# Slot tables filled in the mix stage and expert rows scattered by pick and token, in an encoder layer with a mixture of experts

## The chip, the cores and the metric

The kernel runs on one core of one Trainium2 chip. The metric is the device time of one execution in microseconds (us), the median of several. All of the arithmetic is float32. Engines go by the names of the profile: PE (TensorE matmuls), PEld (its weight loads), DVE (VectorE), ACT (ScalarE), POOL (GpSimd), SP (SyncE, which here only issues DMAs).

## The reference

One encoder layer for 1024 tokens of width 1024: an input projection, a bidirectional state space scan and latent attention side by side, an output projection with layer norm that gives `x1`, and a mixture of experts with a second layer norm. The change touches what comes after the attention:

```python
x1 = _layer_norm(DEEPNORM_ALPHA * x + mix, ln1_g, ln1_b)
scores = sigmoid(x1 @ w_router)                  # 64 experts in 8 groups
# best 4 groups by their two best scores, then the best 6 experts in them
top_w = top_w / (top_w.sum(-1, keepdims=True) + 1e-20) * ROUTED_SCALE
# each expert's tokens are gathered in blocks of 128 rows
hb = silu(xb @ we_gate[e]) * (xb @ we_up[e])     # 1024 -> 256
y  = (hb @ we_down[e]) * wrow[:, None]           # 256 -> 1024
routed[token] += y                               # 6 rows for each token
shared = (silu(x1 @ ws_gate) * (x1 @ ws_up)) @ ws_down
out = _layer_norm(DEEPNORM_ALPHA * x1 + routed + shared, ln2_g, ln2_b)
```

An expert with more than 128 tokens has further blocks of 128 ("over" blocks). Each expert's weights are three matrices of 1 MiB each. 6144 rows (1024 tokens by 6 picks) are real; a block whose expert has fewer than 128 tokens has empty slots.

## The kernel before

Stages follow each other with a barrier between: `project`, `attention`, `s5_scan`, `s5_gate`, `mix_norm_route`, `dispatch`, `moe_experts`, `combine`. Each engine runs its own list in program order and waits on semaphores. An indirect DMA is issued by POOL, which builds its descriptors; SP and ACT issue plain DMAs. The last four stages matter here.

**Mix (`mix_norm_route`).** Eight tiles t of 128 tokens. PE: `turn_x(t)` (transposes of x1), `mix(t + 2)` (32 matmuls of 512 columns), `rank(t - 1)` (each token's place in the queue of each expert), `route(t)` (router logits). DVE: `norm(t + 1)`, `keep_rank(t - 1)`, `route(t)`, which is some 25 short instructions chained by waits. In the last two tiles PE also does half of the shared expert's gate and up matmuls (`shared_gate_up`, L1005). SP writes 24 MiB of zeros to `y_d` for over blocks and each tile of x1 to `x1_d`.

**Dispatch.** DVE counts over blocks and works out, for each token and pick, the slot (expert times 128 plus rank, or a slot in an over block) from `rank` and `counts` (L1332 to L1358). POOL scatters token numbers to the table `slot_tok_d` with 48 indirect DMAs of 4 byte rows (L1379). SP loads the table back once all have landed (L1393), PE turns it (L1412), and DVE writes `block_tok` (L1370), from which gathers take their indices. Beside it PE does the other half of the shared gate and up, and the shared down matmuls, which DVE adds to `k.x` (L1368). ACT loads the weights of the first three experts.

**Experts (`moe_experts`).** 64 main blocks, one for each expert, then the over blocks (here one). Buffers for gathered rows (`xg`), for their transpose (`xgT`) and for the result (`y`) are double, weights lie in a ring of four. For block e:

- POOL `gather(e)`: wait for `turn_x(e - 2)`, copy of four index columns (L1485), four indirect DMAs of 128 rows of 1 KiB (L1489).
- DVE, step i: `turn_x(i + 2)` (L1614, waits for gather i + 2), `hidden(i + 1)` (L1619, L1621), `keep_y(i)` (L1631, the right half of the result out of PSUM), `keep_hT(i + 1)` (L1625).
- PE, step i: `gate_up(i + 1)` (L1516), `down(i)` (L1536), `turn_h(i + 1)` (L1524, waits for `hidden(i + 1)`).
- ACT: sigmoid (L1572), the left half of `keep_y` (L1578), then the write of all 128 rows to `y_d` (L1581).
- SP: weights of block e after `gate_up(e - 4)` and `down(e - 4)` (L1014 to L1016).

**Combine.** POOL gathers, for each tile and pick, 128 rows of 4 KiB from `y_d` by slot (48 indirect DMAs, L1710). PE adds four picks with a diagonal matrix that holds the router weights (ACT makes it, L1735), DVE adds the other two (L1755), adds PE's sum, and does the layer norm (L1758 to L1770). SP writes the tile.

## Time and profile before

| | us |
|---|---|
| median of 3 runs | 1889.31 (1889.1 to 1889.86) |
| profiled execution, its own time | 1872.73 |
| its span, first to last instruction | 1870.9 |
| PE busy, share of the span | 1620.8 (87%) |
| DVE busy | 911.0 (49%) |
| POOL busy | 355.8 (19%) |

The mean granted TensorE clock is 0.914 of full speed. Busy time says how much of the span an engine worked; where an engine is busy all the time it may set the pace, and where it is idle the trace names what ended the wait. Times in rows are counted from the first instruction.

### The profile page before, as it was taken

To read this page: it belongs to the slowest core of one execution; us is meant where nothing else is said; L and a number is where in the kernel's file an instruction comes from. 1 tells how busy PE (TensorE), PEld (TensorE's weight loads), DVE (VectorE), ACT (ScalarE), POOL (GpSimd) and SP (SyncE) were. 2 spreads that over 40 slices of the span, in tenths; PEclk is the share of its full clock that TensorE was granted. 3 is DMA by queue.
4 is the path that set the end of the run, shared out by engine and by line. 5 is a ranking of instruction groups with operands and counts; after the bars stand their busy time and mean duration, and the time that the engine had idled before them with its cause. 6 is when DMAs were issued, how large, how long until landed. Compare 5 with 4: busy or idle time off the path is not lost. (4 is left out here: it accounts for less than half of the span.)

```text
span 1870.9 us, 18631 instructions
## 1 busy us (share of the span) xinstructions
PE 1620.8 (87%) x6004; PEld 929.7 (50%) x6004; DVE 911.0 (49%) x1664; ACT 342.8 (18%) x616; POOL 355.8 (19%) x425
## 2 busy tenths in 40 slices
PE   7989999999665664699989299999999999999775
PEld 4556777777564554245544144444444444444232
DVE  1553444445698884537866133333333333333168
ACT  1303443443412330112200000010100000010010
POOL 0000000000000000000006543333434343343073
PEclk9988999999866666799989699999999999999988
DMA  8010000000411113695008269999999999999296
GB/s 223 12 41 4 4 4 5 5 0 1 42 16 22 19 15 62 230 372 241 35 15 201 97 252 400 401 398 396 395 407 399 394 396 406 397 395 398 104 377 274
DMA packets 117211, 367.34 MB, mean 196 GB/s; under 512 B 38594, under 2 KB 55090, under 8 KB 92210
## 3 DMA queue, kind: packets, MB, share of 16 engines
q1 hardware_dynamic: 84434, 264.00, 39.0%
q0 software_dynamic: 20928, 59.29, 8.1%
q10 hardware_dynamic: 11808, 43.53, 6.6%
q8 instruction: 23, 0.38, 0.1%
q14 instruction: 18, 0.15, 0.0%
HBM read 292.76 MB, written 71.91 MB: 195 GB/s over the span
## 5 line engine op out<-in xcount | busy, mean ns | idle before, releaser
L1516 PE MATMUL moe_p_gu<-ring_gu,moe_xgT 128*128 128x512 f32 x784 | 348.4, 598 | 18.9 <-DVE moe_xgT L1614 18.9
L1489 POOL DMA_INDIRECT moe_xg<-x_d,moe_idx x260 | 247.2, 951 | 114.4 <-issue 63.2
L1516 PEld LDWEIGHTS moe_p_gu<-ring_gu,moe_xgT 128*128 128x128 f32 x784 | 146.9, 192 | 186.4 <-issue 171.1
L1379 POOL DMA_INDIRECT slot_tok_d<-all_const,all_dest_i x48 | 46.5, 970 | 1003.9 <-DVE all_dest_i L1358 989.6
L1536 PE MATMUL moe_p_y<-ring_dn,moe_hT 128*128 128x512 f32 x392 | 176.3, 592 | 0.8 <-DVE moe_hT L1625 0.8
L1619 DVE TENSOR_TENSOR moe_gs<-moe_sig,moe_p_gu 128x256 f32<-128x256 f32 x65 | 27.4, 421 | 303.4 <-ACT moe_sig L1572 303.4
L1614 DVE STREAM_TRANSPOSE moe_xgT<-moe_xg 128x1024 f32<-128x1024 f32 x65 | 131.2, 2020 | 13.0 <-DMA moe_xg<-x_d,moe_idx 11.9
L1572 ACT ACTIVATE moe_sig<-moe_p_gu 128x256 f32<-128x256 f32 x65 | 25.0, 384 | 600.3 <-PE moe_p_gu L1516 600.3
L583 PEld LDWEIGHTS att_p_o<-att_v,att_prT 128*128 128x128 f32 x1024 | 120.4, 192 | 19.5 <-issue 17.6
L583 PE MATMUL att_p_o<-att_v,att_prT 128*128 128x64 f32 x1024 | 123.7, 274 | 1.5 <-DVE att_prT L660 1.5
L530 PE MATMUL att_p_s<-latents_kT,att_qT 96*128 96x512 f32 x256 | 123.6, 607 | 0.0
L646 DVE TENSOR_REDUCE att_nmax<-att_p_s 128x1 f32<-128x1024 f32 x64 | 78.4, 1225 | 92.7 <-PE att_p_s L530 92.4
L1536 PEld LDWEIGHTS moe_p_y<-ring_dn,moe_hT 128*128 128x128 f32 x392 | 74.4, 190 | 94.2 <-issue 94.2
L1631 DVE COPY moe_y<-moe_p_y 128x512 f32<-128x512 f32 x65 | 45.0, 692 | 145.6 <-PE moe_p_y L1536 145.6
L1516 PE MATMUL moe_p_gu<-moe_gu,moe_xgT 128*128 128x512 f32 x256 | 112.5, 592 | 0.0
L753 PE MATMUL ssm_p_v<-ssm_U,ssm_w_in 128*128 x256 | 56.4, 414 | 45.4 <-DVE ssm_gsn L860 31.3
L1724 PE MATMUL comb_p_sum<-comb_yb,comb_diag 128*128 128x512 f32 x128 | 58.7, 613 | 25.0 <-DMA comb_yb<-y_d,all_dest_i 25.0
L753 PEld LDWEIGHTS ssm_p_v<-ssm_U,ssm_w_in 128*128 128x128 f32 x256 | 53.3, 320 | 49.9 <-DVE ssm_gsn L860 34.2
L1516 PEld LDWEIGHTS moe_p_gu<-moe_gu,moe_xgT 128*128 128x128 f32 x256 | 47.5, 191 | 53.6 <-issue 53.6
L616 ACT ACTIVATE att_pr<-att_p_s,att_bias 128x1024 f32<-128x1024 f32 x64 | 71.0, 1110 | 3.1 <-DVE att_bias L647 3.1
L1485 POOL COPY moe_idx<-ring_block_tok 128x4 int32 (+1 forms) x65 | 12.1, 185 | 299.4 <-DVE moe_xgT L1614 291.3
L569 PE MATMUL att_p_t<-all_const,att_pr 128*128 128x128 f32 x512 | 66.9, 274 | 0.0
(319 smaller groups left out, 2178.5 us busy)
## 6 DMA issues: line engine op xcount, KB each, us to landing
ring_gu<-in_we_gate_dram SPq DMA_DIRECT2D x46, 1024.0 KB, 7.9
ring_gu<-in_we_up_dram SPq DMA_DIRECT2D x46, 1024.0 KB, 11.2
ring_dn<-in_we_down_dram SPq DMA_DIRECT2D x46, 1024.0 KB, 13.8
y_d<-moe_y ACTq DMA_DIRECT2D x65, 512.0 KB, 9.3
y_d<-mix_zeros SPq DMA_DIRECT2D x1, 24576.0 KB, 66.2
moe_gu<-in_we_gate_dram SPq DMA_DIRECT2D x16, 1024.0 KB, 8.0
moe_gu<-in_we_up_dram SPq DMA_DIRECT2D x16, 1024.0 KB, 11.3
moe_dn<-in_we_down_dram SPq DMA_DIRECT2D x16, 1024.0 KB, 13.8
```

What stands on the lines that cost most here:

```text
L530: last = nc.tensor.matmul(p_s[:, t % 2, half * 512:(half + 1) * 512], qT[:, u, t * P:(t + 1) * P], kT[:, u, half * 512:(half + 1) * 512], ...
L569: last = nc.tensor.transpose(p_t[:, j, :], pr[:, t % 2, j * P:(j + 1) * P], k.ident)
L583: last = nc.tensor.matmul(p_o[:, 0:DV], prT[:, t % 2, j, :], v[:, u, j, :], start=(j == 0), stop=(j == T - 1))
L616: nc.scalar.activation(pr[:, t % 2, :], p_s[:, t % 2, :], ACT.Exp, bias=bias[:, t % 2:t % 2 + 1], scale=SCALE, accum_out=total[:, t % 4:t ...
L646: ch.link(nc.vector.tensor_reduce(nmax[:, t % 2:t % 2 + 1], p_s[:, t % 2, :], AX.X, ALU.max, negate=True))
L753: last = nc.tensor.matmul(p_v[:, x % 2, part, r, :], w_in[:, gd, part * N:part * N + P], U[:, bass.ds(b * GB + half * 4 + r, 1), :].rearra ...
L1379: nc.gpsimd.indirect_dma_start(k.slot_tok_d[:, :], bass.IndirectOffsetOnAxis(ap=k.dest[:, t * TOP_K + q:t * TOP_K + q + 1], axis=0), k.tok ...
L1489: nc.gpsimd.indirect_dma_start(xg[:, u, g, :], None, x1_quarters, bass.IndirectOffsetOnAxis(ap=idx[:, u, g:g + 1], axis=0)).then_inc(xg_in ...
L1516: last = nc.tensor.matmul(p_gu[:, u, :], xgT[:, u, kk, :], k.moe_gu[v][:, :, kk * F:(kk + 1) * F], start=(kk == 0), stop=(kk == KD - 1))
L1536: last = nc.tensor.matmul(p_y[:, half * 512:(half + 1) * 512], hT[:, u, kk, :], k.moe_dn[v][:, kk * D + half * 512:kk * D + (half + 1) * 512],
L1614: nc.vector.transpose(xgT[:, u].rearrange("p k (g i) -> p g k i", g=NQ), xg[:, u].rearrange("p g (j k) -> p g k j", k=KD)).then_inc(x_turn ...
L1724: last = nc.tensor.matmul(p_sum[:, t % 2, cols], diag[:, t % 2, q, :], yb[:, n % NB, cols], start=(q == 0), stop=(q == PE_K - 1))
```

## The change

- **Mix** takes over the tables. DVE's `place(t - 1)` turns ranks into slots as soon as a tile is ranked (slot = level times 8192 plus expert times 128 plus rank within the level), POOL scatters entries of 12 bytes (token, pick row, router weight) to `slot_d`, which SP has filled with out of range values. After the last tile SP loads the 64 main blocks' part of the table, POOL gathers that of the over blocks, PE turns it, DVE writes `block_tok`, `block_dst` and `block_w`. The b1 addition of `norm` goes to POOL (`shift`), the copy of x1T to ACT alone, and all four parts of the shared gate and up are done here. The zeros are gone.
- **Dispatch** is gone. The shared down matmuls and their additions stand ahead of the experts, and SP loads the first four experts' weights when that stage starts.
- **Experts**: `y` is scaled by the router weight as it leaves PSUM. POOL scatters its rows to `pick_d` (row = pick times 1024 plus token) in place of ACT's write. Gathers and scatters skip rows whose index is out of range. Gathers copy three index sets instead of one.
- **Combine** reads `pick_d` with one plain 3 MiB load for each tile; PE adds with the identity; ACT does the normalization and POOL the b2 addition.

The core of the diff, cut:

```diff
@@ mix_norm_route
+            for part in range(BLOCKS // P):
+                sp.dma_start(k.slot_d[part * P * P:(part + 1) * P * P, :].rearrange("(b s) o -> b (s o)", s=P),
+                             blank[:, :, :].rearrange("p s o -> p (s o)")).then_inc(blank_d, 16)
...
+            sp.wait_ge(scattered, 16 * T * TOP_K)
+            sp.dma_start(entries[OVER:COLS, :, :].rearrange("b s o -> b (s o)"),
+                         k.slot_d[0:N_EXPERTS * P, :].rearrange("(b s) o -> b (s o)", s=P)).then_inc(main_in, 16)
...
+            for t in range(T):
+                if t + 1 < T:
+                    shift(t + 1)
+                if t:
+                    scatter(t - 1)
...
+            shared(2)
             pe.wait_ge(rank_read, T - 1)
             rank(T - 1)
...
+            def place(t):
                 dve.wait_ge(ranked, t + 1)
+                nc.vector.tensor_tensor(hots[:, :, :], hot[:, :, :], p_rank.unsqueeze(1).to_broadcast([P, TOP_K, N_EXPERTS]),
+                                        ALU.mult).then_inc(rank_read, 1)
...
@@ moe_experts
+            def gather(n, col, u, c, free=None):
+                if free is not None:
+                    pool.wait_ge(x_turned, free)
+                nc.gpsimd.tensor_copy(dst[:, c, :], k.block_dst[:, bass.ds(col, 1)]).then_inc(idx_done, 1)
+                nc.gpsimd.tensor_copy(wgt[:, c, :], k.block_w[:, bass.ds(col, 1)]).then_inc(idx_done, 1)
+                nc.gpsimd.tensor_copy(idx[:, u, :], k.block_tok[:, bass.ds(col, 1), :].rearrange("p b g -> p (b g)")).then_inc(idx_done, 1)
+                pool.wait_ge(idx_done, n * 3 + 3)
                 pool.sem_inc(idx_seen, 1)
                 for g in range(NQ):
                     nc.gpsimd.indirect_dma_start(xg[:, u, g, :], None, x1_quarters,
+                                                 bass.IndirectOffsetOnAxis(ap=idx[:, u, g:g + 1], axis=0),
+                                                 bounds_check=NQ * SEQ - 1, oob_is_err=False).then_inc(xg_in[u], 16)
+            def scatter(n, u, c, first=False):
+                pool.wait_ge(y_act, n + 1)
+                pool.wait_ge(y_dve, n + 1)
+                if not first:
+                    pool.wait_ge(y_out, n * 16)
+                pool.sem_inc(y_taken, 1)
+                nc.gpsimd.indirect_dma_start(k.pick_d[:, :], bass.IndirectOffsetOnAxis(ap=dst[:, c, :], axis=0),
+                                             y[:, u, :], None, bounds_check=TOP_K * SEQ - 1,
+                                             oob_is_err=False).then_inc(y_out, 16)
...
+            gather(2, OVER + 2, 0, 2, free=1)
+            scatter(0, 0, 0, first=True)
+            gather(3, OVER + 3, 1, 3, free=2)
+            scatter(1, 1, 1)
+            with pool.Fori(0, E // 4 - 1) as ee:
+                for v in range(4):
+                    e = ee * 4 + v
+                    gather(e + 4, ee * 4 + (OVER + 4 + v), v % 2, v, free=e + 3)
+                    scatter(e + 2, v % 2, (v + 2) % 4)
...
@@ combine
+            picks = k.pick_d.rearrange("(q n) d -> n q d", q=TOP_K)
             for t in range(T):
+                if t >= NB:
+                    sp.wait_ge(summed, t - NB + 1)
+                    sp.wait_ge(x_sum, t - NB + 1)
+                sp.dma_start(yb[:, t % NB, :, :], picks[t * P:(t + 1) * P]).then_inc(y_in[t % NB], 16)
```

`NB` is 4 here, `OVER` 48. The order of DVE's, PE's and SP's steps in the loop over experts is not changed.

## Rows read from the trace of the kernel before

**Rows 1.** Windows: stretch, us, busy PE PEld DVE ACT POOL, PEclk, DMA share, GB/s.

```profile
1304.40:1314.90 10.50, 10.50 (x29) 4.77 (x28) 3.80 (x5) 0.98 (x2) 3.99 (x5) 1.00 1.01 413
1779.00:1871.00 92.00, 58.68 (x128) 24.43 (x128) 70.46 (x88) 12.37 (x41) 49.72 (x48) 0.87 0.83 331
798.00:932.40 134.40, 133.71 (x450) 71.19 (x451) 84.44 (x249) 25.75 (x38) 0.00 (x0) 0.98 0.56 223
...
980.40:1058.80 78.40, 57.88 (x132) 25.46 (x132) 34.74 (x75) 1.19 (x2) 46.54 (x48) 0.87 0.54 125
```

**Rows 2.** Groups by line, 1110 to 1740 us: busy, mean ns | idle before.

```profile
L1516 PE MATMUL moe_p_gu<-ring_gu,moe_xgT 128*128 128x512 f32 x720 | 316.4, 592 | 0.0
...
L1614 DVE STREAM_TRANSPOSE moe_xgT<-moe_xg 128x1024 f32<-128x1024 f32 x59 | 119.3, 2021 | 0.0
```

**Rows 3.** Timeline of one expert block: start us, us, engine, line, operation.

```profile
1304.47 7.03 PE L1516 MATMUL moe_p_gu<-ring_gu,moe_xgT 128*128 128x512 f32 x16
1304.53 0.69 DVE L1631 COPY moe_y<-moe_p_y 128x512 f32<-128x512 f32 x1 [2.23 <-PE moe_p_y L1536]
...
1305.47 2.02 DVE L1614 STREAM_TRANSPOSE moe_xgT<-moe_xg 128x1024 f32<-128x1024 f32 x1
...
1307.66 0.18 POOL L1485 COPY moe_idx<-ring_block_tok 128x4 int32 x1 [4.93 <-DVE moe_xgT L1614]
...
1308.63 0.97 POOL L1489 DMA_INDIRECT moe_xg<-x_d,moe_idx  x1 [0.79 <-POOL moe_idx L1485]
...
1311.95 0.42 DVE L1619 TENSOR_TENSOR moe_gs<-moe_sig,moe_p_gu 128x256 f32<-128x256 f32 x1 [4.46 <-ACT moe_sig L1572]
...
1312.40 0.95 POOL L1489 DMA_INDIRECT moe_xg<-x_d,moe_idx  x1 [0.30 <-issue]
1312.41 0.42 DVE L1621 TENSOR_TENSOR moe_h<-moe_gs,moe_p_gu 128x256 f32<-128x256 f32 x1
...
1314.97 0.69 DVE L1631 COPY moe_y<-moe_p_y 128x512 f32<-128x512 f32 x1 [2.14 <-PE moe_p_y L1536]
```

**Rows 4.** Landing of gathers issued at 1063.73, 1066.94, 1069.44; steady median.

```profile
DMA to landing us min/median/max: 6.7/6.7/6.7
...
DMA to landing us min/median/max: 4.0/4.0/4.0
...
DMA to landing us min/median/max: 2.8/2.8/2.8
...
moe_xg<-x_d,moe_idx POOLq DMA_INDIRECT x235, 6.3
```

**Rows 5.** Timeline, dispatch stage: index cast, then the waiting scatter.

```profile
988.93 0.17 DVE L1358 CAST all_dest_i<-disp_dest 128x6 int32<-128x6 f32 x1
...
989.98 1.18 POOL L1379 DMA_INDIRECT slot_tok_d<-all_const,all_dest_i  x1 [989.55 <-DVE all_dest_i L1358]
```

**Rows 6.** Timeline, end of dispatch and start of the experts.

```profile
1049.89 0.96 POOL L1379 DMA_INDIRECT slot_tok_d<-all_const,all_dest_i  x1 [0.30 <-issue]
1052.02 2.60 SPq L1393 DMA_DIRECT2D disp_toks<-slot_tok_d  x4
...
1057.59 1.00 DVE L1370 TENSOR_SCALAR ring_block_tok<-disp_p_t,all_const 128x448 int32<-128x448 f32 x1 [19.57 <-PE disp_p_t L1412]
1058.86 0.35 SPq L1014 DMA_DIRECT2D moe_gu<-in_we_gate_dram  x1
...
1072.56 7.78 PE L1516 MATMUL moe_p_gu<-ring_gu,moe_xgT 128*128 128x512 f32 x13 [15.02 <-DVE moe_xgT L1614]
```

**Rows 7.** Timeline, end of mix: shared expert on PE, routing on DVE.

```profile
963.01 13.95 PE L1005 MATMUL mix_p_m<-shared_x1T,shared_gu 128*128 128x512 f32 x32
...
963.47 0.23 DVE L1228 TENSOR_TENSOR mix_choice<-mix_score,mix_r_bias 128x64 f32<-128x64 f32 x1 [2.34 <-ACT mix_score L1196]
...
970.62 0.22 DVE L1274 TENSOR_TENSOR mix_seen<-mix_seen,mix_member 128x64 f32<-128x64 f32 x1
```

**Rows 8.** Windows, one stretch of combine, columns as in the first group.

```profile
1810.00:1820.00 10.00, 7.11 (x16) 2.96 (x16) 9.35 (x13) 1.37 (x5) 7.86 (x8) 1.00 1.03 413
```

More of the change, by code:

```diff
@@ L1170, in _ @@
             pe.wait_ge(rank_read, T)
-            pe.wait_ge(member_done, T + 1)
             nc.tensor.matmul(p_rank, k.ones, seen[:, T % 2, :], start=True, stop=True).then_inc(ranked, 1)
+            shared(3)
+            pe.wait_ge(main_in, 16)
+            pe.wait_ge(over_in, 16)
+            for c in range(2):
+                nc.tensor.transpose(p_x[:, NQ + c, 0:COLS], entries[:, :, 1 + c], k.ident[0:COLS, 0:COLS])
+            pe.wait_ge(spread_done, 1)
+            for g in range(NQ):
+                last = nc.tensor.transpose(p_x[:, g, 0:COLS], spread[:, g, :, :].rearrange("b q i -> b (q i)"), k.ident[0:COLS, 0:COLS])
+            last.then_inc(table_turned, 1)
         @block.scalar
@@ L1196, in _ @@
                 nc.scalar.activation(score[:, t % 2, :], p_log, ACT.Sigmoid).then_inc(score_done, 1)
[L1197 to L1199 removed]
+                if t + 2 >= T:
+                    gate(t + 2 - T)
+            gate(2)
+            gate(3)
         @block.vector
@@ new lines, in _ @@
+                if t == T - 1:
+                    dve.sem_inc(member_done, 1)
+                    hidden(0)
+            hidden(1)
+            place(T - 1)
+            dve.wait_ge(ranked, T + 1)
+            ch.link(nc.vector.tensor_scalar(over[:, :], p_rank, float(P), None, ALU.is_gt))
+            for m in range(2, LEVELS):
+                ch.link(nc.vector.scalar_tensor_tensor(over[:, :], p_rank, float(P * m), over[:, :], ALU.is_gt, ALU.add))
+            ch.link(nc.vector.tensor_tensor_scan(over_end[:, :], k.ones[:, 0:N_EXPERTS], over[:, :], 0.0, ALU.mult, ALU.add))
@@ L1461, in _ @@
         def _(sp):
-            for e in range(EARLY, RING):
+            for e in range(RING):
                 load_expert(sp, k, e, e)
@@ new lines, in _ @@
+            gather(E, 0, 0, 0, free=E - 1)
+            scatter(E - 2, 0, 2)
+            scatter(E - 1, 1, 3)
+            n_over = pool.value_load(k.n_over[0:1, 0:1], min_val=0, max_val=OVER)
+            with pool.If(n_over > 0):
+                scatter(E, 0, 0)
+            for j in range(1, 4):
+                with pool.If(n_over > j):
+                    gather(E + j, j, j % 2, j, free=E + j - 1)
+                    scatter(E + j, j % 2, j)
+            with pool.Fori(1, OVER // 4) as round_, pool.If(n_over > round_ * 4):
+                for v in range(4):
+                    j = round_ * 4 + v
@@ L1504, in _ @@
                     with pool.If(n_over > j):
-                        pool.wait_ge(x_turned, j + (E - 1))
-                        gather(j + E, u)
+                        gather(j + E, j, v % 2, v, free=j + (E - 1))
+                        scatter(j + E, v % 2, v)
+            pool.wait_ge(y_out, n_over * 16 + 16 * E)
+            pool.sem_inc(all_out, 1)
         @block.tensor
@@ L1545, in step @@
                 turn_h(n, c + 1)
+            for n in range(2 * T):
+                t, cols = n // 2, slice(n % 2 * 512, (n % 2 + 1) * 512)
+                if n >= 2:
+                    pe.wait_ge(s_read, n - 1)
+                for f in range(KF):
+                    last = nc.tensor.matmul(p_s[:, n % 2, :], k.s_hT[:, f, t * P:(t + 1) * P], k.ws_dn[:, f, cols],
+                                            start=(f == 0), stop=(f == KF - 1))
+                last.then_inc(s_done, 1)
             gate_up(0, 0)
@@ L1745, in _ @@
+            normalize(T - 1)
+            for t in range(T - 3, T):
+                send(t)
         @block.vector
@@ L1809, in build @@
                 mix_norm_route(nc, k)
-        with ExitStack() as experts:
-            sb, _, sem = makers(nc, experts, "ring", k.held)
-            k.moe_gu = [sb(f"gu{e}", [P, 2, KD * F], f32) for e in range(EARLY)]
-            k.moe_dn = [sb(f"dn{e}", [P, KF * D], f32) for e in range(EARLY)]
-            k.block_tok = sb("block_tok", [P, N_EXPERTS + OVER, NQ], i32)
-            k.gu_in = [sem(f"gu_in{e}") for e in range(RING)]
-            k.dn_in = [sem(f"dn_in{e}") for e in range(RING)]
-            dispatch(nc, k)
-            shared.close()
-            moe_experts(nc, k)
+        moe_experts(nc, k)
+        shared.close()
         combine(nc, k)
```

575 lines of the change are left out of this document (262 added, 313 removed).

## The prediction

> **What bounds the kernel now.** I first cut the span into stages and read for each which engine works all the time. In the mix stage's regular part PE is busy 133.7 of 134.4 us, DVE 84.4 [rows 1]: PE sets its pace. The dispatch stage lasts 78.4 us, of which PE works 57.9 and POOL 46.5 [rows 1]; it is a chain, not a full engine. The expert stage, from 1072.6 to some 1772 us, is the largest. The groups by line show that no matmul there waited for anything, and that DVE's transpose never waited for its gather either (idle before: 0.0 for both) [rows 2]. In one block DMA moves 413 GB/s beside it [rows 1], but since PE never waits, bytes are not what it lacks. One block in the timeline shows the order: keep_y's right half at 1304.53 and again at 1314.97, so a period of 10.5 us; PE's gate_up takes 7.03 of it, down and turn_h the rest [rows 3]. Combine takes 92 us, DVE busy for 70.5 of them [rows 1].
>
> The row to keep in mind is POOL's. Its index copy starts at 1307.66, right after the transpose (1305.47 + 2.02) freed the buffer, and its fourth gather starts at 1312.40 [rows 3]. The rows it fetches are transposed two periods after 1305.47, at about 1326.4. A gather thus has some 19 us and needs about 11. That slack is what makes the waits zero.
>
> **The change, the experts.** Skipped slots save (8320 - 6144) rows of 4 KiB, read and written: 17.8 MB, 43 us of DMA at 413 GB/s [rows 1]. It is worth nothing while PE never waits [rows 2]. What matters is POOL's order: gather(n - 1), scatter(n - 3), gather(n). scatter(n - 3) waits for DVE's keep_y(n - 3), and gather(n) stands behind it on POOL, though its buffer has been free for a period. DVE's order is keep_y(n - 3), keep_hT(n - 2), turn_x(n), hidden(n - 1), keep_y(n - 2). So gather(n) starts about when turn_x(n) is already due. DVE stands in turn_x(n), with hidden(n - 1) and keep_y(n - 2) behind it; PE's turn_h(n - 1) waits for hidden(n - 1), and scatter(n - 2) for keep_y(n - 2). That closes a loop from one keep_y to the next, and its length is the new period. From the end of keep_y(n - 3):
>
> - to scatter's start 0.9 (index cast ends 989.10, the scatter that waits for it starts 989.98) [rows 5]
> - scatter's issue 0.95, as a gather's [rows 3]: 1.85
> - three index copies of 0.18, then 0.8 until the first gather starts (1307.84 to 1308.63) [rows 3]: 3.2
> - first to fourth gather start 3.8 (1308.63 to 1312.40) [rows 3]: 7.0
> - landing of the fourth, from its start, 3.0: 10.0
> - turn_x 2.02 and a wake-up of 0.1 [rows 3]: 12.1
> - hidden, 1311.95 to 1312.83 [rows 3]: 13.0
> - keep_y 0.69 [rows 3]: 13.7 us
>
> The landing is the open term. In the steady state it is 6.3 us, with weight loads always in flight. At the stage's start, where a single expert's 3 MiB are loaded from 1058.86 on, gathers that start at 1063.73, 1066.94 and 1069.44 land after 6.7, 4.0 and 2.8 us [rows 4, 6]. In the new loop the weights are issued when down(n - 3) ends, some 3 us ahead of keep_y(n - 3), because DVE comes late to it. The fourth gather then starts 10 us behind them, like the one that took 2.8; I take 3.0 since scatter's rows share the engines. Bounds 2.8 and 6.7.
>
> PE needs 10.5 us of each 13.7 and then waits about 3. A gap may cost clock: after a pause of some 15 us, 13 matmuls took 7.78 us [rows 6] where 16 took 7.03 [rows 3], so about 2 us more. The 3 us of slack cover that.
>
> Gathers 3 to 63 stand in the loop: 61 times (13.7 - 10.5) is +195 us. The first blocks give 1.5 back late, and the last ones, with no transposition ahead of them, are 4.3 early: +192 in all.
>
> The Trainium skill has a rule for one such DMA (DMA: Bandwidth & Descriptors, Anatomy of one DMA, SWDGE path): about 2.0 us plus the bytes at 436 GB/s, an estimate of 2.3 us for 128 KiB. The trace's quietest gathers took 2.8 [rows 4]. By the rule the loop would be 13.0 us and the time some 43 us less; it still speaks against this order.
>
> **Mix and dispatch.** The reference point is the first gate_up, at 1072.56 [rows 6]. Until 932.4 the mix stage keeps PE's pace [rows 1]. What is new beside it is hidden: DVE loses a copy and an addition (about 1.9) and gains place (2.5) in a stage where it had 50 us to spare; POOL's addition has several us until turn_x wants it (its price is in no row; from DVE's 1.2 up to 8 it is covered); six scatters take POOL 7.6 of each tile's 17 us. Then:
>
> - tile 6: turn_x, shared(0) 13.95 [rows 7], rank and route: 950; tile 7 likewise: 968.
> - shared(2) needs a PSUM buffer that DVE frees after place(6) 2.5, route(7) 7.4 (963.47 to 970.84 before) [rows 7] and hidden(0) 1.4: 978. PE idles 10 us, then 14 and 2 for the clock: 994.
> - rank(7) and place(7): 997.5. POOL's six scatters, 1.26 apart, start the last at 1004.7; landed 2.1 later (1049.89 to 1052.02 before) [rows 6]: 1007.
> - table load and over gather 3.3, turning by PE and DVE 3.3, hidden(3) 1.5: 1015. The old dispatch ended at 1058.6 [rows 6].
> - experts: the shared down, 64 matmul passes of 0.44 (7.03 / 16) [rows 3] are 28 us, and turn_x(0) between them costs 1.5: first gate_up at 1044.5. The memset and the first eight gathers are ready by about 1037, also at 6.7 us of landing [rows 4].
>
> That is -28 us. Bounds: -15 if the tail of mix has two more waits of 6 us, -35 if the PE gap closes.
>
> **Combine.** Both kernels read 25.2 MB of rows. One stretch shows DMA at share 1.03 and 413 GB/s [rows 8]; with gains, biases and six written tiles (29.3 MB) the last load lands about 73 us in, as the last gather does. Behind it PE now starts only when the whole tile is there (7.1), then DVE, ACT, DVE, POOL and the write follow: 20 us against some 19. I take +1, from -5 to +7 (POOL's addition at 8).
>
> [...] A token's six rows here lie 4 MiB apart.
>
> **Sum.** 1870.9 - 28 + 192 + 1 = 2035.9 us of span. The profiled execution lasts 1.8 longer than its span, and the median of the runs is 16.6 above it (1889.31 against 1872.73): 2054 us.
>
> **Rivals.**
>
> - *The loop is longer.* If weights and scatters contend to the end, the fourth gather takes 6.7 [rows 4], the loop 17.4: +226, 2280 us. Or PE's clock falls for whole periods: at half speed PE needs 21 us, 7.3 more than the loop; but PE would then be busy throughout, and in busy stretches the granted clock is 0.98 to 1.00 [rows 1, 8]. For both: something above 2190. Against: a slower loop loads less.
> - *Descriptors get cheaper.* 26% of the slots are skipped. If issuing costs by row, five issues shrink by 0.25 each: loop 12.4, 1975 us, inside the range; with a larger fixed saving 1890 to 1965.
> - *The gather is not late (other side).* The loop decides only above the PE period. With -27 elsewhere the change breaks even at 10.94 us, and it is hidden at 10.5. That needs 2.8 to 3.2 us off POOL's part, from keep_y to the fourth gather's start (7.0): skipping would have to cut each of five issues by 0.6. Then 1889.3 - 27, about 1862 us. For it: no row prices an issue with bounds. Against: the scatter of 4 byte rows costs 0.96 like the gather of 1 KiB rows [rows 3, 6], so bytes don't set it.
> - *Combine's pitch.* At half of 413 GB/s the 25.2 MB take 61 us more: 2115 us, inside the range.
>
> **How the numbers follow.** The forecast, a loop of 12.4 to 16, has 0.68; a longer one 0.14; one between break-even and 12.3 0.08; the hidden gather 0.08 (of which 0.01 ends near no change); the pitch 0.02. Predicted 2054 us. The low end takes the landing of 2.8 and cheaper issues (2054 - 12 - 76, about 1965); the high end 2190 leaves the case of 6.7 outside but takes a landing of 5.2. Faster by over 0.2% (what this measurement can tell from no change) 0.07, within it 0.01, slower 0.92.
>
> **What would show it.** Right: DVE's transpose idle for some 9 us before each block, ended by the gather's DMA; POOL's scatter released by DVE's keep_y; turn_h released by hidden; a period near 13.7, with PE idle 2 to 3 us in each; DMA in the stage near 285 GB/s; first gate_up near 1045. Wrong: a period of 10.5 and a transpose that never waits, POOL issues well under 0.7 us, or a granted clock near half in the expert stage.

## The result and the profile after

The changed kernel takes 2100.91 us (median of 4 runs, 2092.57 to 2102.01) against 1889.59 us (median of 4, 1889.1 to 1893.22) of the kernel before on the same chip: the ratio is 1.1104, with a 95% interval from 1.1073 to 1.1136. It is slower by 11%. The profiled execution took 2092.57 us, its span is 2090.8 us, and its mean granted clock is 0.888 where before had 0.914.

The costliest groups of the page: line, engine, operation, tiles and count | busy us, mean ns of one | idle time before them and what ended it.

```profile
L1531 PE MATMUL moe_p_gu<-moe_gu,moe_xgT 128*128 128x512 f32 x1040 | 518.1, 656 | 3.6 <-DVE moe_xgT L1631 3.6
L1631 DVE STREAM_TRANSPOSE moe_xgT<-moe_xg 128x1024 f32<-128x1024 f32 x65 | 131.3, 2019 | 626.6 <-DMA moe_xg<-x_d,moe_idx 625.9
...
L1487 POOL DMA_INDIRECT pick_d<-moe_y,moe_dst x65 | 66.5, 1024 | 467.3 <-issue 413.6
L1539 PE MATMUL moe_p_h<-all_const,moe_h 128*128 128x128 f32 x130 | 37.3, 378 | 154.9 <-DVE moe_h L1638 154.9
```

They answer to [rows 2]. The transposition, which never waited, now waits 626.6 us, before 61 of the 65 blocks for its gather's DMA. PE's idle time stands at `turn_h`, behind DVE's `hidden`. The gate_up matmuls wait for nothing themselves but take 656 ns instead of 592.

One block, timeline with the weight loads of PE left out (start us, us, engine, line, operation):

```profile
1413.19 0.75 DVE L1648 TENSOR_SCALAR moe_y<-moe_p_y,moe_wgt 128x512 f32<-128x512 f32 x1
...
1413.67 7.03 PE L1531 MATMUL moe_p_gu<-moe_gu,moe_xgT 128*128 128x512 f32 x16
...
1414.97 1.02 POOL L1487 DMA_INDIRECT pick_d<-moe_y,moe_dst  x1 [6.26 <-issue]
...
1417.29 1.05 POOL L1476 DMA_INDIRECT moe_xg<-x_d,moe_idx  x1 [0.85 <-POOL moe_idx L1472]
...
1421.26 1.00 POOL L1476 DMA_INDIRECT moe_xg<-x_d,moe_idx  x1 [0.30 <-issue]
...
1424.97 2.00 DVE L1631 STREAM_TRANSPOSE moe_xgT<-moe_xg 128x1024 f32<-128x1024 f32 x1 [10.66 <-DMA moe_xg<-x_d,moe_idx]
...
1427.65 0.74 DVE L1648 TENSOR_SCALAR moe_y<-moe_p_y,moe_wgt 128x512 f32<-128x512 f32 x1
1427.78 0.70 PE L1539 MATMUL moe_p_h<-all_const,moe_h 128*128 128x128 f32 x2 [3.64 <-DVE moe_h L1638]
```

This is the block of [rows 3] again. keep_y ends at 1413.94 and at 1428.39, so this period is 14.45 us instead of 10.5. The profile names no releaser for the scatter here ("issue"), and DVE's keep_y for only 5 of the 65; what ties it to keep_y is its start, 1.02 to 1.04 us behind keep_y in every block from 1110 to 1700 us. So the scatter starts 1.03 us behind keep_y, the fourth gather 7.3 us behind it (7.0 forecast), the transposition 3.7 us after that (3.0 forecast), and keep_y ends 3.4 us after the transposition started. The mean over the 60 periods from 1079.4 to 1934.2 us (starts of transpositions) is 14.25.

Windows (stretch, us, busy PE PEld DVE ACT POOL, PEclk, DMA share, GB/s): mix, the loop over the experts, combine.

```profile
798.00:932.00 134.00, 133.31 (x450) 70.78 (x449) 80.37 (x264) 28.31 (x38) 40.75 (x31) 0.98 0.12 40
...
1110.00:1700.00 590.00, 489.66 (x1077) 212.89 (x1078) 157.34 (x208) 43.99 (x82) 227.65 (x333) 0.90 0.73 274
...
1992.00:2091.00 99.00, 58.96 (x128) 24.77 (x128) 67.32 (x80) 12.83 (x17) 23.21 (x8) 0.81 0.78 308
```

The mix stage keeps PE's pace as before [rows 1]. In the loop PE is busy 83% of the time, the granted clock is 0.90, and DMA moves 274 GB/s where it moved 413 [rows 1]. Timeline from the last scatters of mix to the first expert block:

```profile
994.65 0.96 POOL L1119 DMA_INDIRECT slot_d<-all_entry,all_dest_i  x1 [20.60 <-DVE all_dest_i L1331]
...
998.86 0.32 SPq L1099 DMA_DIRECT2D expert_d<-mix_where_i  x1
...
1000.97 0.96 POOL L1119 DMA_INDIRECT slot_d<-all_entry,all_dest_i  x1 [0.30 <-issue]
1007.14 0.30 SPq L1101 DMA_DIRECT2D all_over_expert<-expert_d  x1
1008.89 0.58 SPq L1103 DMA_DIRECT2D mix_entries<-slot_d  x1
1009.69 0.89 POOL L1133 DMA_INDIRECT mix_entries<-slot_d,mix_where_i  x1 [7.76 <-DMA slot_d<-all_entry,all_dest_i]
...
1047.07 7.03 PE L1531 MATMUL moe_p_gu<-moe_gu,moe_xgT 128*128 128x512 f32 x16
```

The first gate_up stands at 1047.07, 25.5 us ahead of before [rows 6]. And the end of the experts:

```profile
1974.54 0.75 DVE L1648 TENSOR_SCALAR moe_y<-moe_p_y,moe_wgt 128x512 f32<-128x512 f32 x1 [4.16 <-PE moe_p_y L1551]
1976.14 0.97 POOL L1487 DMA_INDIRECT pick_d<-moe_y,moe_dst  x1 [17.91 <-DVE moe_y L1648]
1992.43 8.04 SPq L1718 DMA_DIRECT2D comb_yb<-pick_d  x3
```

From the last keep_y to the first issue of combine are 17.1 us; in the trace of before they were 7.9 (1771.36 to 1779.21). So the spans differ in four places:

| | before | after | difference |
|---|---|---|---|
| start of the first gate_up | 1072.6 | 1047.1 | -25.5 |
| first gate_up to end of last keep_y | 698.8 | 928.2 | +229.4 |
| to the first issue of combine | 7.9 | 17.1 | +9.3 |
| combine | 91.7 | 98.4 | +6.7 |
| span | 1870.9 | 2090.8 | +219.9 |

### The profile page after: what moved, and what is told of

Read it like the earlier page. It is cut to its first block and busy times, and to the rows that moved or that the text cites. A ratio compares the mean times of both kernels' runs of the same rounds, so it can differ in the third digit from the quotient of the medians.

```text
span 2090.8 us, 18962 instructions
## 1 busy us (share of the span) xinstructions
PE 1696.8 (81%) x6006; PEld 946.2 (45%) x6006; DVE 892.5 (43%) x1658; ACT 352.4 (17%) x592; POOL 451.4 (22%) x590
## 5 line engine op out<-in xcount | busy, mean ns | idle before, releaser
L1531 PE MATMUL moe_p_gu<-moe_gu,moe_xgT 128*128 128x512 f32 x1040 | 518.1, 656 | 3.6 <-DVE moe_xgT L1631 3.6
L1631 DVE STREAM_TRANSPOSE moe_xgT<-moe_xg 128x1024 f32<-128x1024 f32 x65 | 131.3, 2019 | 626.6 <-DMA moe_xg<-x_d,moe_idx 625.9
L1531 PEld LDWEIGHTS moe_p_gu<-moe_gu,moe_xgT 128*128 128x128 f32 x1040 | 216.5, 214 | 263.5 <-issue 263.5
L1551 PE MATMUL moe_p_y<-moe_dn,moe_hT 128*128 128x512 f32 x520 | 233.9, 592 | 1.7 <-DVE moe_hT L1642 1.7
L1487 POOL DMA_INDIRECT pick_d<-moe_y,moe_dst x65 | 66.5, 1024 | 467.3 <-issue 413.6
L1539 PE MATMUL moe_p_h<-all_const,moe_h 128*128 128x128 f32 x130 | 37.3, 378 | 154.9 <-DVE moe_h L1638 154.9
L1551 PEld LDWEIGHTS moe_p_y<-moe_dn,moe_hT 128*128 128x128 f32 x520 | 98.6, 190 | 125.5 <-issue 124.4
L1539 PEld LDWEIGHTS moe_p_h<-all_const,moe_h 128*128 128x128 f32 x130 | 21.2, 205 | 205.3 <-DVE moe_h L1638 202.5
L1738 PE MATMUL comb_p_sum<-comb_yb,all_const 128*128 128x512 f32 x128 | 59.0, 618 | 36.7 <-DMA comb_yb<-pick_d 36.7
L615 ACT ACTIVATE att_pr<-att_p_s,att_bias 128x1024 f32<-128x1024 f32 x64 | 71.0, 1110 | 3.1 <-DVE att_bias L646 3.1
L1004 PE MATMUL mix_p_m<-mix_x1T,mix_gu 128*128 128x512 f32 x128 | 58.3, 615 | 9.5 <-DVE shared_hT L1337 9.5
L620 ACT ACTIVATE att_prT<-att_p_t 128x512 f32<-128x512 f32 x64 | 38.2, 597 | 138.5 <-PE att_p_t L568 138.5
```

Source lines behind the costliest of these rows:

```text
L615: nc.scalar.activation(pr[:, t % 2, :], p_s[:, t % 2, :], ACT.Exp, bias=bias[:, t % 2:t % 2 + 1], scale=SCALE, accum_out=total[:, t % 4:t ...
L1487: nc.gpsimd.indirect_dma_start(k.pick_d[:, :], bass.IndirectOffsetOnAxis(ap=dst[:, c, :], axis=0), y[:, u, :], None, bounds_check=TOP_K * ...
L1531: last = nc.tensor.matmul(p_gu[:, u, :], xgT[:, u, kk, :], k.moe_gu[v][:, :, kk * F:(kk + 1) * F], start=(kk == 0), stop=(kk == KD - 1))
L1551: last = nc.tensor.matmul(p_y[:, half * 512:(half + 1) * 512], hT[:, u, kk, :], k.moe_dn[v][:, kk * D + half * 512:kk * D + (half + 1) * 512],
L1631: nc.vector.transpose(xgT[:, u].rearrange("p k (g i) -> p g k i", g=NQ), xg[:, u].rearrange("p g (j k) -> p g k j", k=KD)).then_inc(x_turn ...
L1738: last = nc.tensor.matmul(p_sum[:, t % 2, cols], k.ident, yb[:, t % NB, q, cols], start=(q == 0), stop=(q == PE_K - 1))
```

## The experiments

The theory is the prediction's: gather(n) stands behind scatter(n - 3) on POOL, and that closes a loop whose steps add up. Its rivals are that the extra POOL work or the skipped rows cost the time, and, once the loop had measured longer than its steps, that something outside this chain sets it. Runs that were measured once are compared by their profiled spans. The profiled execution of the kernel before, at 1870.9 us, is shorter than its others by some 17 us (see the last point of the next section).

**e1 and e2: the scatter moved behind later gathers.** POOL issues gather(n) and then scatter(n - 4) in e1; in e2 scatter(n - 4) ahead of gather(n) and scatter(n - 3) behind it, in a loop of eight blocks. The rings of `dst` and `wgt` grow from four to eight. All DMAs are the same. The diff is e1's, cut; `S` is 4.

```diff
-                    gather(e + 4, ee * 4 + (OVER + 4 + v), v % 2, v, free=e + 3)
-                    scatter(e + 2, v % 2, (v + 2) % 4)
+                    n = ee * 8 + (v + 8)
+                    gather(n, ee * 8 + (OVER + 8 + v), v % 2, v, free=ee * 8 + (v + 7))
+                    scatter(ee * 8 + (v + 8 - S), (v - S) % 2, (v - S) % 8)
```

> The changed kernel with one thing moved: POOL issues gather(n) ahead of scatter(n - 4) (the changed kernel has it behind scatter(n - 3)); the small buffers of row numbers and weights are 8 deep, so that this is possible. Bytes, skipped rows, bounds checks, copies and the new mix and combine stages stay. Theory (the wait of gather(n) behind keep_y(n - 3) closes a loop of 14.25 us): the transpose never waits, the period is PE's 10.5 us, and the 61 periods give back 61 x 3.75 = 229 us: profiled span about 1862 us, faster than the kernel before. Rival (scatters and gathers on one queue, or the dearer issues with bounds, cost the time, wherever they stand): POOL has 5 issues of about 1.3 and copies, some 8.5 us in each block, and the scatter's landing is long; period 11 to 14 us, span 1890 us or more.

> The same with POOL's order scatter(n - 4), gather(n), scatter(n - 3): one step later than in the changed kernel, one earlier than in the run with n - 4 behind the gather. The fourth gather starts some 7.3 us behind keep_y(n - 4) and lands at most 6.7 later, 14 us; turn_x(n) is due at 10.9 and is needed, with hidden(n - 1) behind it, only at some 19.5. Theory: period 10.5 us, within 5 us of the order with n - 4 behind the gather, though DVE waits some 3 us for each gather. Rival (what counts is contention on POOL's queue): between that run and the changed kernel, period about 12.

Measured: e1 takes 1859.61 us (median of 4) against 1888.99, a ratio of 0.9842 (0.9826 to 0.9859), with a span of 1858.0. e2 has a span of 1857.0. In e1, groups by line from 1110 to 1740 us:

```profile
L1532 PE MATMUL moe_p_gu<-moe_gu,moe_xgT 128*128 128x512 f32 x939 | 414.4, 594 | 4.0 <-DVE moe_xgT L1635 4.0
...
L1635 DVE STREAM_TRANSPOSE moe_xgT<-moe_xg 128x1024 f32<-128x1024 f32 x58 | 117.1, 2018 | 1.1 <-issue 1.1
```

The transposition waits for nothing again, and the first gate_up to the last keep_y take 697.0 us (1046.2 to 1743.2). The same scatters, copies and bounds cost nothing once no gather stands behind a late scatter: the order costs 233 us of span, and without it the change is a gain of 1.6% (29.4 us of the medians). Both runs came as the theory said.

**e8: e1 with the empty slots' rows fetched.** The gathers skip nothing (an empty slot fetches the row of one of the tokens 0 to 127; the scatter still skips it).

```diff
-            nc.vector.tensor_scalar(blank[:, :, 0], k.chunk, float(SEQ), None, ALU.add)
+            nc.vector.tensor_scalar(blank[:, :, 0], k.chunk, 0.0, None, ALU.add)
```

> POOL's order as in the run with gather(n) ahead of scatter(n - 4) (span 1858.0), but empty slots hold token 0 to 127, so that gathers skip nothing (scatters still do). 2176 rows of 4 KiB more are read, 8.9 MB, 22 us of DMA at 413 GB/s. Theory (PE sets the period of 10.5, bytes are hidden): within 3 us of 1858. Rival (the skipped rows are part of why that order beats the kernel before by 13 us): some 10 us or more longer.

Measured: span 1858.3, with 386 GB/s in the loop instead of 374. The skipped rows read are worth nothing here.

**e4: the kernel before with the wait alone.** POOL's gather(n) also waits for keep_y(n - 3). There is no scatter, and plain writes and unbounded gathers stay.

```diff
             with pool.Fori(2, E // 2) as ee:
                 for u in range(2):
                     e = ee * 2 + u
                     pool.wait_ge(x_turned, e - 1)
+                    pool.wait_ge(y_dve, e - 2)
                     gather(e, u)
```

> The kernel before with the changed kernel's order alone: POOL waits for y_dve of block n - 3 ahead of gather(n). No scatter, no bounds, all rows moved, ACT writes as before. Loop by the rows: wake-up 0.2, one copy and its wake-up 1.0, first to fourth gather 3.8, landing X, turn_x with wake-up 2.1, hidden 0.9, keep_y 0.7: 8.7 + X. Theory: the weight loads finish ahead of the last gather, X = 2.8 to 3.5, period 11.5 to 12.2, 60 to 105 us slower than the kernel before (span 1931 to 1976). If X stays at 6.3 as in the kernel before, the period is 15.0 and it is 270 us slower. Rival (the order costs nothing, the scatter does): no change.

Measured: span 2126.2, +255 us. Of these, 13.4 us lie ahead of the edit: the dispatch stage, which e4 leaves as it is, writes `block_tok` at 1071.02 instead of 1057.59. From the first gate_up to the last keep_y it is +238 us (937.2 against 698.8), so the wait alone costs as much as the change (+229), although its chain is one scatter shorter. That is more than the steps expected (60 to 105 us) and less than with a landing of 6.3 (270 us): the loop was not a plain sum. Timeline of e4, the rows of one block:

```profile
1305.94 0.33 SPq L1014 DMA_DIRECT2D ring_gu<-in_we_gate_dram  x1
...
1306.83 0.18 POOL L1485 COPY moe_idx<-ring_block_tok 128x4 int32 x1 [8.16 <-DVE moe_y L1637]
...
1311.57 0.95 POOL L1489 DMA_INDIRECT moe_xg<-x_d,moe_idx  x1 [0.30 <-issue]
...
1318.57 2.00 DVE L1620 STREAM_TRANSPOSE moe_xgT<-moe_xg 128x1024 f32<-128x1024 f32 x1 [11.64 <-DMA moe_xg<-x_d,moe_idx]
```

The fourth gather starts 5.0 us behind keep_y and lands 7.0 us later, 12.6 us after the weights issued in front of it. This is one of the long landings, 6.9 to 7.4 us; they alternate with ones of 2.9 to 4.8, with a few between, and the mean is 5.6.

**e3: the changed kernel with the index copies ahead of the scatter.** They leave the chain, so POOL's part should shrink by about 1 us.

```diff
-                    gather(e + 4, ee * 4 + (OVER + 4 + v), v % 2, v, free=e + 3)
-                    scatter(e + 2, v % 2, (v + 2) % 4)
+                    copies(n, ee * 8 + (OVER + 8 + v), v % 2, v, free=ee * 8 + (v + 7))
+                    scatter(ee * 8 + (v + 5), (v + 5) % 2, (v + 5) % 8)
+                    fetch(n, v % 2)
```

> The changed kernel's order kept (gather's DMAs behind scatter(n - 3)), but gather's three index copies stand ahead of that scatter. Theory: everything between keep_y and the fourth gather adds to the period one for one; the copies and the wake-up behind them take 1.29 us of it (1416.00 to 1417.29 in the changed kernel), of which the 0.3 between two issues stays: period 14.25 - 1.0 = 13.25 us, 61 us less, span about 2030 us. Rival (landing and contention set the period): no change within 15 us, because earlier gathers only meet more weight traffic.

Measured: span 2092.7, no gain. The theory of a chain that only adds up fell here. Scatter to fourth gather is 5.3 us instead of 6.3 in nearly every block, and the microsecond is gone: the mean landing is 0.6 us longer, and keep_y waits 0.4 us longer for PE's `down`. Both traces alternate; the changed kernel over two periods:

```profile
1305.26 0.33 SPq L1013 DMA_DIRECT2D moe_gu<-in_we_gate_dram  x1
...
1309.44 9.82 PE L1531 MATMUL moe_p_gu<-moe_gu,moe_xgT 128*128 128x512 f32 x16
...
1316.82 0.99 POOL L1476 DMA_INDIRECT moe_xg<-x_d,moe_idx  x1 [0.30 <-issue]
1319.01 2.03 DVE L1631 STREAM_TRANSPOSE moe_xgT<-moe_xg 128x1024 f32<-128x1024 f32 x1 [8.96 <-DMA moe_xg<-x_d,moe_idx]
1319.10 3.60 PE L1551 MATMUL moe_p_y<-moe_dn,moe_hT 128*128 128x512 f32 x8
...
1322.84 0.75 DVE L1648 TENSOR_SCALAR moe_y<-moe_p_y,moe_wgt 128x512 f32<-128x512 f32 x1 [1.04 <-PE moe_p_y L1551]
1322.87 0.33 SPq L1013 DMA_DIRECT2D moe_gu<-in_we_gate_dram  x1
...
1330.92 1.00 POOL L1476 DMA_INDIRECT moe_xg<-x_d,moe_idx  x1 [0.30 <-issue]
...
1335.20 2.01 DVE L1631 STREAM_TRANSPOSE moe_xgT<-moe_xg 128x1024 f32<-128x1024 f32 x1 [11.28 <-DMA moe_xg<-x_d,moe_idx]
```

In the first period the weights were issued at 1305.26, the fourth gather starts 11.6 us behind them and lands after 2.2. But gate_up, after PE's 3.8 us pause, takes 9.82 instead of 7.03 us, so `down` is late (1319.10). With it SP's next weights are late (1322.87), and so is DVE's keep_y, which waits 1.04 us for it: here PE's own work, and not the gather, ends the period. In the second period the fourth gather starts only 8.1 us behind those, and its rows are there after 4.3, 12.3 us behind the first weight issue. With the copies ahead (e3, transposition at 1333.17, weights at 1320.73) this is 12.4 again, the landing 5.4. The DMA packets of the changed kernel's trace fit: the weights issued at 1305.26 have moved by 1315.57, ahead of the fourth gather, those issued at 1322.87 by 1333.98, 3.1 us behind its start and 1.2 us ahead of the transposition. Over the stretch from 1110 to 1700 us gate_up takes 8.1 to 9.9 us in every second block, behind a pause of 3.4 to 5.2 us (once 8.1), and 7.03 in the others, behind at most 1.3. The granted clock is 0.72 from 1309.5 to 1319.2 and 1.00 from 1322.8 to 1329.7. New theory: in every second period the rows arrive when the 3 MiB of weights do, and the weights are late because PE's gate_up ran at a lower clock. Rival: the landing is long by itself.

**e5 and e6: weights issued behind the gathers.** SP issues the weights of block e only when gather(e - 1) has landed; e6 has the copies ahead as well.

```diff
                     sp.wait_ge(y_done, e * 2 - (2 * RING - 2))
+                    sp.wait_ge(landed, e)
                     load_expert(sp, k, v, e)
```

> The changed kernel; SP issues the weights of block e only once gather(e - 1) has landed (DVE signals it ahead of its transpose). The ring of four leaves more than a period for it. What the two runs that gave no gain show: in every second period the transpose comes 12.4 us behind the issue of the weights, wherever the fourth gather stood (landing 3.6 to 5.8), in the others 2.1 to 2.9 behind the fourth gather. New theory: gathers land with the end of the weight burst in front of them, and this second loop (down to weights to landing to transpose to hidden to turn_h to gate_up to down, two periods long) sets the mean. With weights behind the gathers every landing is 2.1 to 2.9, the period 10.7 + 2.6 = 13.3 us, no more alternation, 55 us less: span about 2036 us. Rival (only the chain on POOL counts, landing is what it is): no change, or a loss where the weights come late.

> Both edits: index copies ahead of the scatter, weights behind the landing. If the weight burst is what swallowed the 1.0 us that the copies ahead should give, the chain is now 13.3 - 1.0 = 12.3 us; but PE at its lower clock in gate_up needs 0.7 + 8.8 + 3.6 = 13.1 us, so it can't get below about 13 unless PE's gaps (now 2 us) leave its clock up. Expected period 12.3 to 13.1, span 1975 to 2022 us, and less than with late weights alone. Rival: as e5 or as the changed kernel.

**e7: PE's pause filled.** e3 with two matmuls of 512 columns more in each block behind `down` (four records, 1.88 us together), whose result nothing uses.

```diff
+                for _ in range(2):
+                    nc.tensor.matmul(p_s[:, 0, :], k.ident, k.x[:, 0, 0:512], start=True, stop=True)
```

> Index copies ahead of the scatter (2092.7 us of span by itself) and two extra matmuls of 512 columns on PE in each main block, between down and turn_h, into a PSUM buffer that nothing reads: 1.76 us more PE work in a gap of 5 us. Their result is not used. Theory (gaps lower PE's clock, gate_up takes 8.4 to 9.9 us in place of 7.03, down ends late and so the weights are issued late): with the gap filled the clock stays up, and the loop over two periods is 12.4 + 2.1 + 0.8 + 0.7 + 7.0 + 3.6 = 26.6, period 13.3: 55 us less in spite of more work, span about 2037 us. Rival (the clock is not in the loop): no change, or up to 1.76 x 64 = 110 us more.

Measured: spans of 2046.6 (e5), 2027.9 (e6) and 2040.1 us (e7). Windows 1110 to 1700 us of e5, e6 and e7, one fence for each kernel, columns as above:

```profile
1110.00:1700.00 590.00, 495.32 (x1138) 214.69 (x1136) 164.21 (x217) 47.20 (x88) 241.67 (x348) 0.96 0.79 290
```
```profile
1110.00:1700.00 590.00, 506.60 (x1162) 219.38 (x1161) 169.62 (x225) 47.96 (x90) 244.64 (x358) 0.96 0.81 298
```
```profile
1110.00:1700.00 590.00, 553.60 (x1320) 241.87 (x1320) 166.25 (x222) 47.09 (x88) 242.42 (x352) 1.00 0.79 294
```

Mean parts of a period, in us, from the same traces (1110 to 1700 us; for the changed kernel the 60 periods). They are: from the end of keep_y to the start of the fourth gather; its landing, read at the start of the transposition; from there to the end of keep_y without waiting; what keep_y waited for `down`.

| | POOL | landing | turn_x to keep_y | wait for `down` | period |
|---|---|---|---|---|---|
| forecast | 7.0 | 3.0 | 3.7 | 0 | 13.7 |
| changed kernel | 7.38 | 3.29 | 3.45 | 0.12 | 14.25 |
| e3 | 6.40 | 3.92 | 3.48 | 0.50 | 14.30 |
| e4 | 5.00 | 5.64 | 3.40 | 0.27 | 14.31 |
| e5 | 7.43 | 2.65 | 3.43 | 0.02 | 13.53 |
| e6 | 6.38 | 3.38 | 3.44 | 0 | 13.20 |
| e7 | 6.38 | 3.58 | 3.44 | 0 | 13.40 |

In e5 the gathers land in 2.3 to 3.1 us, the alternation of the landing is gone, and the span is 44 us shorter than the changed kernel's (55 expected) though the weights start later. That the weight burst holds back the gather is shown by this, and the rival falls. In e6 the copies ahead give 19 us more, but the span misses its range of 1975 to 2022: the fourth gather, now earlier, starts ahead of the end of the weight burst again and lands after 3.2 to 4.0 us in nearly every block, so 0.7 of the microsecond is lost again. In e7 the granted clock of the loop is 1.00 and gate_up 594 ns for each matmul; with more matmuls than e3 its span is 52.6 us shorter, as expected. The transposition comes 12.6 to 13.5 us behind the weights' first issue. So the lower clock costs time in two ways: e7 takes 0.50 us off each period because keep_y no longer waits for `down`, and 0.34 because the landings of 5.4 us and more are gone.

**e9, e10, e11: can the fixed kernel do better?** All stand on e1. e9 has one question ahead of the loops over further rounds of over blocks. There is only one over block in this data. The loops of PE, ACT and DVE start at round 0, and their question (any over block?) still lets them in, so only POOL and SP are spared.

```diff
-            with pool.Fori(1, OVER // 8) as round_, pool.If(n_over > round_ * 8):
+            with pool.If(n_over > 8), pool.Fori(1, OVER // 8) as round_, pool.If(n_over > round_ * 8):
```

> The kernel with the scatter moved behind the later gather (profiled span 1858.0 us), with one edit: each engine asks once whether there are any over blocks beyond the first four (SyncE, TensorE: also the first four) or eight before it enters the loop over their rounds, where so far it entered the loop and asked in every round. There are none in this data but the first. Theory 1 (the empty rounds are the 16.65 us from the last keep_y to the first load of the combine, which were 7.85 in the kernel before): the gap falls to 7 to 9 us, span 1849 to 1851. Theory 2 (the gap is the last scatter's issue and its landing in DRAM, and the close of the stage): it stays at 16 to 17 us, span 1857.5 to 1858.5. In between (12 us) both have a part. Everything else stays.

e10 adds the b2 addition on DVE and, in mix, `rank(T - 1)` ahead of `shared(2)`:

```diff
-                nc.vector.tensor_tensor(k.x[:, t, :], k.x[:, t, :], g2[:, :], ALU.mult).then_inc(scaled, 1)
+                ch.link(nc.vector.tensor_tensor(k.x[:, t, :], k.x[:, t, :], g2[:, :], ALU.mult))
+                nc.vector.tensor_tensor(k.x[:, t, :], k.x[:, t, :], b2[:, :], ALU.add).then_inc(out_done, 1)
...
-            shared(2)
             pe.wait_ge(rank_read, T - 1)
             rank(T - 1)
             pe.wait_ge(rank_read, T)
             nc.tensor.matmul(p_rank, k.ones, seen[:, T % 2, :], start=True, stop=True).then_inc(ranked, 1)
+            shared(2)
             shared(3)
```

> The same with two more edits, each in a stage of its own, so that the profile shows each alone. (b) In the combine the second layer norm's addition of b2 runs on VectorE, in place, right behind the multiplication by g2, and GpSimd does nothing: VectorE's two additions of expert rows (4.50 us a tile beside GpSimd's addition, 2.47 where it is idle) and the tail (27.9 us from the last landing to the end) shrink. The loads set the pace (8.8 us a tile at 358 GB/s), so only the tail gains: 98.2 becomes 92 to 95 us if VectorE's stretching comes from GpSimd's addition; if it does not, VectorE has 1.2 us more per tile and the combine grows to 100 or more. (c) In the mix stage TensorE ranks the last token tile before, not after, the third part of the shared gate and up (16.5 us): the last six scatters start 10 to 15 us sooner, and the stage ends with the fourth part and not with the tables: the experts' first weights issue 3 to 5 us sooner than 1016.6. If the slot table's way through DRAM is not what ends the stage, nothing changes there. Sum with the first edit at 7 to 9 us: span 1858.0 - 8.5 - 5 - 4.5 = 1840 (1836 to 1846); with the first edit worth nothing 1848.5.

e11 writes the first over block out by itself on all engines, with one question (more than one?) ahead of the rest.

```diff
+            with pe.If(n_over > 0):
+                over_block(0, 0)
+            with pe.If(n_over > 1):
+                for v in range(1, RING):
```

> The kernel with all three edits (profiled span 1843.9 us; from the last keep_y to the combine's first load 13.8 us), with the first edit made whole: there is one over block in this data, so TensorE, ScalarE and VectorE still entered their loop over the rounds and asked in each, and all engines asked seven times within the first round. Now the first over block stands by itself, and one question (more than one over block?) stands ahead of all the rest, on every engine. Theory 1 (what is left of the gap is still the empty questions and rounds, on the engines that I left in the loop): the gap falls from 13.8 to 7 to 9 us and the span to 1837 to 1839. Theory 2 (the rest is the last scatter's landing in DRAM and the close of the stage): it stays at 13 to 14 us, span 1843 to 1844. The mix stage, the loop's period (10.5 us) and the combine (92.8 us) stay as they are.

Measured: e9 has a span of 1853.5 us. e10 takes 1845.69 us (median of 5) against 1892.58, a ratio of 0.9747 (0.9733 to 0.9761), span 1843.9. e11 takes 1844.33 against 1890.45, 0.9756 (0.9743 to 0.9769), span 1843.5. Timeline of e10, the end of mix, of the experts, and the last tiles of combine:

```profile
1006.65 0.37 PE L1225 MATMUL mix_p_x<-all_const,mix_entries 112*128 112x112 f32 x2
...
1010.79 0.36 SPq L1013 DMA_DIRECT2D moe_gu<-in_we_gate_dram  x1
...
1736.55 0.75 DVE L1652 TENSOR_SCALAR moe_y<-moe_p_y,moe_wgt 128x512 f32<-128x512 f32 x1 [4.15 <-PE moe_p_y L1552]
1738.16 0.97 POOL L1487 DMA_INDIRECT pick_d<-moe_y,moe_dst  x1 [18.40 <-DVE moe_y L1652]
1751.10 15.38 SPq L1727 DMA_DIRECT2D comb_yb<-pick_d  x4
...
1826.82 2.48 DVE L1776 TENSOR_TENSOR all_x_sb<-all_x_sb,comb_yb 128x1024 f32<-128x1024 f32 x2
```

- (a) The gap to combine is 16.7 us in e1, 13.8 in e9 and e10 and 12.4 in e11. So e9 falls between its two theories, and the questions and rounds that e9 and e11 take away are 4.3 us of the gap. e11's span still gains nothing against e10: its combine takes 94.3 us for 92.8, for a reason that is open. So the gap falls less than its first theory says, and the span is the second's. What fills the other 12.4 us was not tried apart. In the changed kernel the scatter starts 0.85 us behind keep_y and its last packet has moved by 1978.4, 14 us ahead of combine's first issue.
- (b) Combine falls from 98.2 to 92.8 us, as expected: DVE's two additions take 2.48 us for a tile and not 4.50.
- (c) The turning of the tables starts right behind `shared(3)`, and the weights issue at 1010.79. In e1 they issue at 1016.63 and in e9, with the same mix stage, at 1014.88; so 4 to 6 us are (c)'s.

## Why the prediction was right, and where its sizes were off

Slower was given 0.92, and 2100.9 us lies inside the range of 1965 to 2190. The forecast of 2054 us is 47 too low. The way is no luck, since the loop is shown; that the size came so near is in part, since errors of both signs met in it. By its own steps:

- **POOL's order closes the loop: right, and shown.** e1 and e2 take the late scatter away from ahead of the gather and the loop is gone, e4 puts the wait alone into the kernel before and the loop is there. Of the signs forecast these are in the trace: the transposition waits for the gather's DMA, turn_h for `hidden`, DMA moves 274 GB/s (285 forecast), the first gate_up stands at 1047. Two came otherwise: the profile mostly names no releaser for the scatter (its start behind keep_y stands for it), and PE does not pause 2 to 3 us in each period but 3.4 to 5.2 in every second one (once 8.1) and at most 1.3 in the others.
- **The rivals.** "The gather is not late" and "descriptors get cheaper" fall: an issue with bounds takes 1.00 us and not 0.95, and the four are 1.31 us apart and not 1.26.
- **The period, 13.7 forecast, 14.25 measured: three terms too small, one too large.** POOL's part measured 7.38 for 7.0 (+0.38: the wake-up is 1.03 for 0.9, the issues are longer, and two periods have 8.4 and 9.9), the landing 3.29 for 3.0 (+0.29), the wait for `down` 0.12 for nothing; the steps from turn_x to keep_y overlap and measured 3.45 for 3.7 (-0.25). Over 60 periods these are 33 of the 37 us between +192 and +229. So the mean landing was nearly right, but by two values that the sum does not have: it alternates between 2.1 to 2.9 and 3.5 to 4.7 us. One landing of 5.6, of a gather that started 0.4 us ahead of the next block's weights, stands outside.
- **The step that was wrong in kind: "The 3 us of slack cover that", said of the clock.** They do not cover PE's own work in every block: in 9 of the 60 periods (19 of 40 in e3) keep_y waits for `down`, up to 1.1 us (2.1 in e3). And a gate_up of up to 9.9 us makes `down` late, `down` releases the weights, and weights issued later hold the gather back. The prediction had the weights issued with `down` and a price for the clock, and did not join them. e3, e5, e6 and e7 show it. e5, whose fourth gathers start at the end of the burst or behind it, is 44 us shorter.
- **The Trainium skill's rule** for one such DMA (DMA: Bandwidth & Descriptors, Anatomy of one DMA, SWDGE path) gives an estimate of 2.3 us for 128 KiB; here the gathers that start behind the weight burst land after 2.1 to 2.9 us (2.2 from 1316.82 to 1319.01), so the trace agrees with it. The gathers that end with a weight burst it does not price.
- **Mix and start, -28 forecast, -25.5 measured.** The last scatter starts at 1000.97, earlier than the 1004.7 forecast, but its landing is the term mis-sized: POOL's gather of the over blocks' table waits for it until 1009.69, and SP's table load until 1008.89, so it came some 7.9 us behind the start and not 2.1. The small write of `expert_d`, issued at 998.86, took 8.3 us as well. Why both took so long is open; their packets had moved by 1002.7. The first weights issue at 1017.46, where the stage was to end at 1015. The POOL addition takes 2.35 us there and is hidden.
- **The end of the experts, 0 forecast, +9.3 measured: missed.** No step of the prediction priced the way from the last keep_y to combine. e9 and e11 show 4.3 us of it to be empty rounds; the rest is open.
- **Combine, +1 forecast, +6.7 measured.** The last load lands some 70 us after the first issue (73 forecast), and DMA moves 403 GB/s from 1994 to 2062.5, so the 4 MiB between the six rows of a token cost nothing here. The Trainium skill (DMA: Bandwidth & Descriptors, Latency and other measured facts) has 103 GB/s for tiles whose partitions lie 4 MiB apart, and 214 where that pitch is padded by 4 KiB. Here neighbouring partitions lie 4 KiB apart, so no run of this case has that pattern. The tail is 28 us for 20. Timeline of the changed kernel, near the end:

```profile
2069.29 4.50 DVE L1775 TENSOR_TENSOR all_x_sb<-all_x_sb,comb_yb 128x1024 f32<-128x1024 f32 x2
2069.45 3.25 POOL L1727 TENSOR_TENSOR all_x_sb<-all_x_sb,comb_b 128x1024 f32<-128x1024 f32 x1 [5.57 <-DVE all_x_sb L1791]
...
2078.27 2.34 POOL L1727 TENSOR_TENSOR all_x_sb<-all_x_sb,comb_b 128x1024 f32<-128x1024 f32 x1 [5.57 <-DVE all_x_sb L1791]
2078.30 2.33 DVE L1787 SCALAR_TENSOR_TENSOR comb_nbias<-comb_mv,comb_rstd 128x1 f32<-128x1 f32 x1
```

DVE's second addition, and even an operation on a single column, last as long as POOL's addition beside them. e10 takes POOL's away, and combine is 5.4 us shorter than in e1.
- **From span to median, 18.4 us forecast, 10.1 measured** (2100.91 against 2090.8): that took 8 off the 55 us by which the span was too low. The forecast took the 16.6 us between the median and the profiled execution of the kernel before as a constant, but they need not come with the changed kernel: its own are 8.3, and in e1, e10 and e11, which have no dispatch stage either, the median is 0.2, 0 and 1.0 us below the profiled execution. A likely place is that stage: in e4's trace, with the same dispatch, its end comes 13.4 us later than in the trace of before: PE's shared down matmuls stop four times, for 4.3 to 7.6 us, three of them for DVE's additions. No trace of a 1889 us execution is on record, so this is not shown. If it holds, the change's start is worth some 13 us more than the -25.5 of the two traces, and most of the difference between e1's gain by medians (29.4 us) and by spans (12.9) is accounted for.

## What to carry to other kernels

Where one engine issues both the fetch of the next block and the write of a finished one, the order of the two can be worth more than the change itself (here 233 us of span): put the fetch first and let the write be a block later. When a change makes an engine pause, follow what that engine releases as well as its own work; here a pause lowered the granted clock, the longer matmuls delayed the result and a weight burst, and the burst delayed the gather for which the engine then paused again. Price the joints of the stages as well: from the last result to the next stage's first load, and from the last load to the end.
